# A reordered first stage, and recurrent gate products of split fp16 operands, in a one-core encoder step

### What is the reference?

```python
shift, scale, gate = adaln(c, mod_mix_w[l], mod_mix_b[l])   # silu(c) @ w + b
h = modulate(x, norm_mix_g[l], shift, scale)                # rmsnorm(x, g) * (1 + scale) + shift
q, k, v, rx, rg, ga, gb = jnp.split(h @ w_in[l], SPLIT_POINTS, axis=-1)
attn, k_new, v_new = mixer_a_prompt(q, k, v, rel_bias_table[l])    # band attention, relative bias
xc, cr_new = causal_dwconv(rx, cr_prev, rnn_conv_w[l], rnn_conv_b[l])
hseq, h_new = rg_lru(xc, h_prev, ...)
rnn = hseq * jax.nn.gelu(rg)
merged = sigmoid(ga) * (attn @ w_branch[l, :D_ATTN]) + sigmoid(gb) * (rnn @ w_branch[l, D_ATTN:])
x = x + gate[:, None, :] * (merged @ w_out[l])
# then a gated ConvFFN and a final rmsnorm

def rg_lru(x, h0, wa, ba, wx, bx, lam):          # 8 blocks of 64 channels
    xb = x.reshape(B, T, N_RNN_BLOCKS, RNN_BLOCK)
    r = sigmoid(einsum('btni,nij->btnj', xb, wa) + ba)
    ig = sigmoid(einsum('btni,nij->btnj', xb, wx) + bx)
    a = exp(-RG_C * r * softplus(-lam))
    u = sqrt(1 - a * a) * (ig * x)
    # hs[t] = a[t] * hs[t-1] + u[t]
```

### What was edited?

First stage: the bias band is stored by GpSimd after its last half-group, not after the eighth. The value weights are loaded, scaled and split in two halves of four blocks, with the second column group between the two loads, and some loads wait for others. A group's parts are made in the order 0, 7, 1, 5 (the first halves of both tiles, then the second halves) rather than 0, 1, 7, 5, and TensorE does blocks 0 to 3 of both tiles and then blocks 4 to 7 of both.

Rounds: the gate weights are loaded into `bufT`, split by ScalarE and VectorE into `gws`, and each convolved chunk is split into `xsp` by one more instruction on each of the two engines; a gate product is three fp16 products in place of one fp32 product. The scale is taken back in the tanh that reads it.

```diff
--- before.py
+++ after.py
@@ -88,6 +88,8 @@
+        xsp_lo = carve(at, WC, F16)[0]
         fhold, at = carve(at, 44 * 4)
@@ -132,7 +134,8 @@
         mst = at_(51207, 2 * WC, F16).rearrange("p (s t) -> p s t", s=2)
-        gw = at_(51560, 2 * P).rearrange("p (g m) -> p g m", g=2)
+        xsp = [at_(37687, WC, F16), xsp_lo]
+        gw, gws = bufT[:, 0:2 * P], at_(51560, 4 * P, F16).rearrange("p (s n) -> p s n", s=2)
         praw = [at_(37888, D), at_(38912, D)]
@@ -233,6 +236,8 @@
+        mod_first = sem("first_weights_or_crow")
         mod_filled = sem("mod_filled")
@@ -271,6 +276,8 @@
+        gw_hi, gw_lo, x_xhi, x_xlo = wv_hi, wv_split, n_hi, n_lo
         x_pad = sem("x_pad")
@@ -315,7 +322,7 @@
         m_stored = [sem(f"m_stored{i}") for i in range(2)]
-        crow_ready = crow_loaded = mod_first = sem("first_modulation_or_crow")
+        crow_ready = crow_loaded = wv_first = mod_first
         crow_sig = sem("crow_sig")
@@ -448,7 +455,7 @@
-        A_ORDER, B_ORDER = (0, 1, 7, 5), (3, 4, 2, 6)
+        A_ORDER, B_ORDER = (0, 7, 1, 5), (3, 4, 2, 6)
         N_SEQ = [("A", 0)] + [t for p in range(1, NP) for t in (("A", p), ("B", p - 1))] + [("B", NP - 1)]
@@ -523,14 +530,17 @@
             sp.wait_ge(mw_loaded[1], 16)
-            sp.dma_start(wv_raw, a["w_v"]).then_inc(wv_loaded, 16)
+            sp.dma_start(wv_raw[:, 0:4], a["w_v"][:, 0:4]).then_inc(wv_first, 16)
             column_group(0)
+            sp.wait_ge(mw_loaded[3], 16)
             column_group(1)
-            sp.wait_ge(mw_loaded[3], 16)
+            sp.dma_start(wv_raw[:, 4:8], a["w_v"][:, 4:8]).then_inc(wv_loaded, 16)
+            sp.wait_ge(xr_loaded[0], 16)
             token_tile(2)
...
             column_group(3)
+            sp.wait_ge(wv_loaded, 16)
             token_tile(4)
@@ -611,7 +621,8 @@
                         sp.wait_ge(x_gate, 2 * NS * j)
-                    sp.dma_start(gw, a["w_rgate"][j]).then_inc(gw_loaded, 16)
+                        sp.wait_ge(x_d2, 3 * NS * j)
+                    sp.dma_start(gw, a["w_rgate"][j].rearrange("p g m -> p (g m)")).then_inc(gw_loaded, 16)
                 if r and kind_of(r - 1) == GATES:
@@ -877,10 +888,9 @@
                 modulate0(e)
-                if e == 7:
-                    pool.dma_start(band_d.rearrange("q h n -> h q n"),
-                                   bass.AP(bias_d.tensor, P - 1, [[768, 8], [-1, P], [1, BAND]]))\
-                        .then_inc(band_stored, 16)
+            pool.dma_start(band_d.rearrange("q h n -> h q n"),
+                           bass.AP(bias_d.tensor, P - 1, [[768, 8], [-1, P], [1, BAND]]))\
+                .then_inc(band_stored, 16)
@@ -907,7 +917,7 @@
                 if n == 0:
-                    pool.wait_ge(crow_ready, 48 + 4)
+                    pool.wait_ge(crow_ready, 64 + 4)
                 else:
@@ -976,15 +986,15 @@
                 else:
-                    h = A_ORDER.index(c)
-                    if h % 2 == 0:
-                        act.wait_ge(n_mod, 2 * p + h // 2 + 1)
+                    h = int(c in (7, 5))
+                    if c in (0, 7):
+                        act.wait_ge(n_mod, 2 * p + h + 1)
                     else:
-                        act.wait_ge(n_modp, 2 + 2 * p + h // 2 + 1)
+                        act.wait_ge(n_modp, 2 + 2 * p + h + 1)
                 if p == 0 and c == 4:
...
                 if p == 0 and c == 6:
-                    act.wait_ge(wv_split, 1)
+                    act.wait_ge(wv_split, 2)
                 act.activation(part_of0(c, 0, p), block_of0(p, c), ACT.Copy).then_inc(n_hi, 1)
@@ -1004,21 +1014,26 @@
             mod_row(1)
-            act.wait_ge(wv_loaded, 16)
-            act.activation(wv[:, 0], wv_raw, ACT.Copy, scale=WSF).then_inc(wv_hi, 1)
+            act.wait_ge(wv_first, 32)
+            act.activation(wv[:, 0, 0:4], wv_raw[:, 0:4], ACT.Copy, scale=WSF).then_inc(wv_hi, 1)
             modulate0(0)
...
             mod_row(3)
+            act.wait_ge(wv_loaded, 16)
+            act.activation(wv[:, 0, 4:8], wv_raw[:, 4:8], ACT.Copy, scale=WSF).then_inc(wv_hi, 1)
             n = 0
             for p in range(NP):
-                for h in range(2):
-                    if p or h:
-                        modulate0(2 * p + h)
-                        high0(p, A_ORDER[2 * h])
-                    high0(p, A_ORDER[2 * h + 1])
+                if p:
+                    modulate0(2 * p)
+                    high0(p, 0)
+                modulate0(2 * p + 1)
+                for c in A_ORDER[1:3]:
+                    high0(p, c)
                 if p == 0:
-                    for t in token_tiles(1):
-                        squares0(t)
+                    squares0(2)
+                high0(p, 5)
+                if p == 0:
+                    squares0(3)
                     for t in token_tiles(1):
@@ -1136,15 +1151,25 @@
+            def gate_weights_hi(j):
+                act.wait_ge(gw_loaded, 16 * j + 32)
+                act.activation(gws[:, 0], gw, ACT.Copy, scale=WS).then_inc(gw_hi, 1)
...
+            def chunk_hi(j, s):
+                n, w = NS * j + s, chunk(s)[1]
+                act.wait_ge(x_conv, 3 * n + 3)
+                keep_above_zero(act, x_gate, 2 * n)
+                act.activation(xsp[0][:, 0:w], bufX[s % 2][:, 0:w], ACT.Copy, scale=XS).then_inc(x_xhi, 1)
...
                 cols = rowA[:, t0:t0 + w]
-                act.activation(cols, ps[:, 4, 0:w], ACT.Tanh, scale=0.5, bias=half_bias(0, j)).then_inc(x_act, 1)
+                act.activation(cols, ps[:, 4, 0:w], ACT.Tanh, scale=0.5 * CS, bias=half_bias(0, j)).then_inc(x_act, 1)
                 act.wait_ge(x_gate, 2 * n + 2)
                 keep_above_zero(act, x_d2, 3 * (n - 1))
-                act.activation(bufI[s % 2][:, 0:w], ps[:, 5, 0:w], ACT.Tanh, scale=0.5, bias=half_bias(1, j)).then_inc(x_act, 1)
+                act.activation(bufI[s % 2][:, 0:w], ps[:, 5, 0:w], ACT.Tanh, scale=0.5 * CS, bias=half_bias(1, j)).then_inc(x_act, 1)
                 act.wait_ge(x_act, 4 * n + 1)
@@ -1186,13 +1211,16 @@
                     rnn_hi(j, 1)
+                    chunk_hi(j, 2)
                 if i == 2:
...
                     rnn_hi(j, 4)
+                    chunk_hi(j, 5)
                 for q in range(3):
...
                 if i == 0:
+                    gate_weights_hi(j)
                     pads(j)
@@ -1204,12 +1232,17 @@
                     proj_hi(r + 1, 1)
+                if i == 0:
+                    chunk_hi(j, 0)
+                if i == 1:
+                    chunk_hi(j, 3)
                 for q in range(3):
...
                     gates(j, 0)
+                    chunk_hi(j, 1)
                 if i == 1:
@@ -1231,6 +1264,7 @@
                 if i == 1:
+                    chunk_hi(j, 4)
                     root(j, 3)
@@ -1311,7 +1345,7 @@
                 if g == 4:
-                    act.wait_ge(crow_loaded, 48)
+                    act.wait_ge(crow_loaded, 64)
                     act.wait_ge(th_stored[0], 32 * KT)
@@ -1720,16 +1754,21 @@
             first_coefficients(0)
-            for e in range(2):
-                normed0(e)
-            dve.wait_ge(wv_hi, 1)
-            dve.scalar_tensor_tensor(wv[:, 1], wv_raw, WSF, wv[:, 0], ALU.mult, ALU.subtract).then_inc(wv_split, 1)
...
+            def value_weights_lo(h):
+                dve.wait_ge(wv_hi, h + 1)
+                k = slice(4 * h, 4 * h + 4)
+                dve.scalar_tensor_tensor(wv[:, 1, k], wv_raw[:, k], WSF, wv[:, 0, k], ALU.mult, ALU.subtract)\
+                    .then_inc(wv_split, 1)
...
+            normed0(0)
+            value_weights_lo(0)
             for p in range(NP):
...
                     if p == 0 and c == 0:
+                        normed0(1)
                         first_coefficients(1)
+                        value_weights_lo(1)
                 if p == 0:
@@ -1843,6 +1882,16 @@
+            def gate_weights_lo(j):
+                dve.wait_ge(gw_hi, 2 + j + 1)
+                dve.scalar_tensor_tensor(gws[:, 1], gw, WS, gws[:, 0], ALU.mult, ALU.subtract).then_inc(gw_lo, 1)
...
+            def chunk_lo(j, s):
+                n, w = NS * j + s, chunk(s)[1]
+                dve.wait_ge(x_xhi, 8 * NP + n + 1)
+                dve.scalar_tensor_tensor(xsp[1][:, 0:w], bufX[s % 2][:, 0:w], XS, xsp[0][:, 0:w], ALU.mult, ALU.subtract)\
+                    .then_inc(x_xlo, 1)
@@ -1910,13 +1959,17 @@
                     rnn_lo(j, 1)
+                    chunk_lo(j, 2)
                 if i == 2:
...
                     rnn_lo(j, 4)
+                    chunk_lo(j, 5)
                 if i == 0:
+                    gate_weights_lo(j)
                     conv(j, 0)
+                    chunk_lo(j, 0)
                     conv(j, 1)
@@ -1928,8 +1981,11 @@
                         proj_lo(r + 1, c)
+                        if c == 0 and i == 1:
+                            chunk_lo(j, 3)
                 if i == 0:
                     recur1(j, 0)
```

(43 more changed lines are left out.)

### What did one profiled run look like?

One profiled execution on the slowest core, in us unless ns is written; L12 is line 12 of the kernel. 1 busy time (PEld: TensorE's weight loads), 2 busy tenths in 40 slices (PEclk: granted clock), 3 DMA queues, 4 the chain that ended last, 5 costly groups with the idle time before them and its releaser, 6 DMA issues.

```text
span 2769.8 us, 49106 instructions
## 1 busy us (share of the span) xinstructions
PE 2710.2 (98%) x19010; PEld 1818.2 (66%) x19010; DVE 1595.1 (58%) x3089; ACT 1291.0 (47%) x2468; POOL 312.7 (11%) x303
## 2 busy tenths in 40 slices
PE   7899999999999999999999999999999999999998
PEld 2466666666668887558996666666666666666665
DVE  5866464654646666776787777666777663211112
ACT  4866464745656664114556454454455452211111
POOL 2610000000017898000000000000000000000000
PEclk9999999999999999999999999999999999999999
DMA  8721222031284441566551111111111155222311
GB/s 281 217 78 60 100 76 102 24 106 70 98 217 118 119 176 51 217 217 178 132 137 47 62 62 46 62 52 56 62 62 47 60 196 176 79 92 89 97 43 42
DMA packets 214196, 291.09 MB, mean 105 GB/s; under 512 B 58688, under 2 KB 163136, under 8 KB 209296
## 3 DMA queue, kind: packets, MB, share of 16 engines
q1 hardware_dynamic: 204112, 277.44, 31.5%
q10 hardware_dynamic: 8848, 8.74, 0.9%
q0 software_dynamic: 1072, 2.65, 0.3%
HBM read 201.96 MB, written 89.46 MB: 105 GB/s over the span
## 4 chain that ended last, share of the span: by engine, by line
PE 86%; DMA 4%; DVE 4%; ACT 3%; issue 2%; POOL 1%; SPq 0%; DVEq 0%; ACTq 0%; POOLq 0%
PE ps L2467 72%; PE ps L2556 4%; PE ps L2543 3%; PE ps L2570 2%; PE ps L2532 2%; PE ps L2445 1%; DMA arena<-in_w_mod_rest 1%; DMA arena<-in_x_cols 1%; PE ps L2507 1%; ACT arena L1247 1%; POOL arena L874 1%; DMA arena<-in_w_mod 1%; ACT arena L1254 1%; DMA gates<-arena 1%; DVE arena L2047 0%
## 5 line engine op out<-in xcount | busy, mean ns | idle before, releaser
L2467 PE MATMUL ps<-arena 128*128 128x352 f16 (+1 forms) x15048 | 2087.9, 301 | 4.4 <-ACT arena L1417 1.5
L2467 PEld LDWEIGHTS ps<-arena 128*128 128x128 f16 x15048 | 1410.5, 97 | 682.0 <-issue 7.3
L2344 DVE SCALAR_TENSOR_TENSOR arena<-ps,arena 128x352 f32<-128x352 f32 (+1 forms) x64 | 29.9, 490 | 355.3 <-PE ps L2467 355.3
L1405 ACT ACTIVATE arena<-ps 128x352 f32<-128x352 f32 x264 | 119.6, 464 | 194.2 <-PE ps L2467 194.2
L1586 ACT ACTIVATE arena<-arena 128x352 f32<-128x352 f32 x48 | 23.8, 495 | 379.2 <-DVE arena L2344 379.2
L2570 PE MATMUL ps<-arena 128*128 128x424 f16 (+1 forms) x960 | 172.5, 341 | 3.0 <-DVE arena L2047 2.4
L2168 DVE SCALAR_TENSOR_TENSOR arena<-arena 128x512 f16<-128x512 f32 x154 | 103.7, 688 | 122.5 <-ACT arena L1369 122.5
L2556 PE MATMUL ps<-arena 128*128 128x64 f32 (+2 forms) x1200 | 148.0, 268 | 0.5 <-DVE arena L2011 0.5
L2570 PEld LDWEIGHTS ps<-arena 128*128 128x128 f16 x960 | 92.1, 97 | 82.9 <-DVE arena L2047 2.5
L1070 ACT ACTIVATE arena<-ps 128x352 f32<-128x352 f32 x192 | 83.0, 462 | 135.2 <-PE ps L2467 135.1
L2556 PEld LDWEIGHTS ps<-arena 128*128 128x128 f32 (+2 forms) x1200 | 142.0, 189 | 2.5 <-issue 0.6
(11 more groups left out here) (207 smaller groups left out, 2584.4 us busy)
## 6 DMA issues: line engine op xcount, KB each, us to landing
arena<-in_w_up SPq DMA_DIRECT2D x44, 512.0 KB, 3.9
ffn_hidden<-arena SPq DMA_DIRECT2D x44, 512.0 KB, 3.3
arena<-ffn_hidden SPq DMA_DIRECT2D x5, 3872.0 KB, 15.2
arena<-gates SPq DMA_DIRECT2D x8, 2112.0 KB, 9.8
arena<-in_w_proj SPq DMA_DIRECT2D x32, 512.0 KB, 4.6
gates<-arena SPq DMA_DIRECT2D x16, 1024.0 KB, 8.2
arena<-in_w_mod_rest SPq DMA_DIRECT2D x32, 512.0 KB, 4.9
arena<-in_w_down SPq DMA_DIRECT2D x7, 1408.0 KB, 6.9
```

Source lines behind the costliest of these rows:

```text
L1405: act.activation(fcp[(0, 1, 2, 0)[i]][q], ps[:, bank_of((0, 2, 3, 4)[i], q), 0:CF], ACT.Copy, scale=CSF)\
L2467: mm = pe.matmul(out, wt[:, k, wp, :], act_t[:, k, hp], start=(first and k == 0 and n == 0), stop=(last and k == K - 1 and n == 2), skip_g ...
```

### What were the times without the change?

| | before |
|---|---|
| time, median of 3 runs | 2776.89 us (2771.22 to 2779.85) |
| profiled execution: time, span | 2771.57 us, 2769.8 us |
| mean granted TensorE clock | 0.994 |
| PE busy | 2710.2 us (98%) |
| DVE busy | 1595.1 us (58%) |
| ACT busy | 1291.0 us (47%) |
| POOL busy | 312.7 us (11%) |
| chain that ended last | PE 86%, DMA 4%, DVE 4%, ACT 3% |

### What happened to the run time?

New time over old: 1.0042, so close to no change.

The change made the kernel slower: 2786.54 us (median of 8 runs, 2782.07 to 2791.44) against 2775.51 us before (8 runs, 2771.22 to 2781.73), a ratio of 1.0042 with a 95% interval of 1.0032 to 1.0052. The profiled execution took 2782.91 us, with a span of 2781.1 us and a mean granted clock of 0.991.

The account below looks back on a forecast made before the run. The prediction took TensorE, busy for 98% of the span, to bound the kernel. Its terms, -9 - 2 - 6.5 + 2.5 = -15 us, gave 2762 us, with a range of 2753 to 2773.

Parts of the forecast that it names:

- Step one: First stage: moving the band store later removes about 7 us of an 8.1 us gap and 2.8 us of slow group, about 9.
- Step two: Head of the first stage: half of the value weights' 4.33 us low part leaves the path to the first product, 2 us.
- Step three, TensorE's own work at the gates: Gate products in the rounds: a pair falls from 1.18 to 0.91 us, 6.5 us less over 24 pairs.
- Step three, the waits: Gates in the rounds: added instructions between convolution and product, and the first round's weight split, charged 2.5 us of waits.
- worst case: TensorE waits about 1 us at each of 24 gate pairs; ScalarE limits the first stage, keeping half its 11 us: 2789 us.

### Why was the prediction right in the first stage and wrong in the rounds?

**The main cause.** The kernel became 11.0 us slower (2786.54 against 2775.51) because the splits of the gate operands stand at places in the queues of ScalarE and VectorE where TensorE must wait for what is behind or ahead of them. Between the gate pair of chunk 4 (the two gate products of that piece of at most 353 tokens) and that of chunk 5 TensorE idles 2.5 us and then 1.6 to 2.9 us, in each of the four channel blocks, 18.5 us of waits against one of 1.3 before; the stretch is 18.9 us longer in all. With only the gate part of the change the kernel took 2791.95 us, 16.1 over before. With the whole change but the splits of chunks 3 and 4 placed later, the same instructions, the four waits of 2.5 us became 0.64, the stretches 7.1 us shorter in all and the time 6.6 us less; with those of chunks 2 and 5 directly behind their convolution, and those of chunks 3 and 4 at the change's places, the stretches became 3.4 us shorter and the time 4.4 less. So the place is shown as the cause of some 10.5 us of the 18.9, by two moves made one at a time; what they give together was not run.

The rest is in part the work itself. The convolution of chunk 5 comes a fixed time behind the landing of a gate row's store, for which VectorE waits 5.3 to 6.7 us in the change. From that landing to the gate pair it is 4.98 us before, 6.99 with the change and 6.12 with the splits directly behind the convolution: 0.87 of the 2.0 us that were added are the place, and 1.1 are the two splits of the chunk, about 0.5 us on each engine, which no place takes away. By this estimate the added work makes some 4.6 us over four blocks; no run shows it by itself, and what is left of the 18.9 us beyond it stays open.

**Step one, the band store's collision: right where it left.** The prediction held that the store of the bias band slowed the column loads, and that moving it would give about 9 us. In the change the gap of 8.1 us and the slow group are gone; with the band store alone put back, a column load took 16.27 us again, the gap returned, and the first stage ended at 152.86 us instead of 142.31: 10.5 us. The same kernel took 6.1 us more than the change, not 10.5 (with the intervals of both it is not clear of noise); its entry to the rounds had the old length of 21.50 us, as the store no longer disturbed the place it had moved to.

**What step one left out: where the store moved to.** It took 17 to 20 us wherever it stood, and behind the last half-group it met the store of the last value tile, which then took 7.2 us to land instead of 2.3. ScalarE waits for that landing with two weight splits, and the copies that TensorE waits for, behind it in its queue:

```profile
out_v_sample<-arena SPq DMA_DIRECT2D x1, 128.0 KB, 7.2
...
154.58 1.15 ACT L1062 ACTIVATE arena<-arena 128x512 f16<-128x512 f32 x2 [7.78 <-DMA out_v_sample<-arena]
```

TensorE idled 3.0 us and then ran at a lower clock; the entry to the rounds became 4.75 us longer. With the store held until the first gate pair, the entry had its old length of 21.50 us, and the kernel took 4.4 us less. The prediction counted the gain of taking the transfer away and no price for putting it down.

**Step two, the value weights in halves, about 2 us: right in kind, smaller in size.** The first value product started at 40.02 us instead of 44.43, but the second group at 58.11 instead of 62.21, behind a wait of 2.88 us on VectorE and at a lower clock, so that by the fifth group 1.8 us were left (93.39 against 95.23). With the band store put back the stage ended at 152.86 us against 154.06 before, so the halves and the new order gave 1.2 us. First stage in all: 11 us forecast, 11.75 measured, a closeness that owes something to luck, as the store's part was 10.5 for 9 and the halves' 1.2 for 2. The first-stage part by itself made the kernel 8.5 us faster (ratio 0.9968), with a wait of 2.2 us at the same entry to the rounds.

**Step three, TensorE's own work at the gates: right.** Forecast 1.18 to 0.91 us for a pair; measured 0.90, as the marks 168.56 and 169.46 of the trace show. This saved 24 x 0.28 = 6.7 us. By the Trainium skill, "FP8 and Floating Point Precision", section TensorE Precision Notes, an fp32 product takes four passes through the array; 4 x 353 columns at 2.4 GHz are an estimate of 0.59 us, and the trace agrees with 1.18 us for the pair.

**Step three, the waits: this is the step that failed.** The prediction charged 2.5 us for all 24 pairs; 17.2 us more than before were measured (18.5 less 1.3). Its own worst case put 1 us on every pair, which was wrong as well: ahead of 20 of the 24 pairs TensorE waits for nothing, and all of it lies in four stretches. Of the 26.3 us between the forecast (-15) and the difference of the two traces (+11.3), these waits make 14.7, the entry to the rounds 4.75 and products at a lower clock in the rounds 4.9, which the prediction put at nothing; 2.1 lie behind the rounds, without a cause shown. Two readings of the trace before would have told. First, slack: ScalarE began the last evacuation of the second round at 234.13 us, and TensorE asked for it at 235.19, with the first copy done at about 234.6. That is 0.6 us of slack in the densest stretch, with two instructions more on each engine to go ahead of it. Second, the pair of chunk 5 already waited 1.30 us for the convolution in the first block, and in the second block VectorE had finished its convolution at 409.94 for a product at 410.36, 0.4 us of slack; what is put behind the convolution there beyond that comes out as a wait. The mean load of ScalarE (47%) and VectorE (58%) said nothing of either.

**How 0.5 us of work became 2.5 us of wait.** The high part of chunk 4 waited 1.81 us for VectorE's convolution, and the square root of chunk 3, which needed nothing of it, stood behind:

```profile
222.86 0.50 ACT L1162 ACTIVATE arena<-arena 128x353 f16<-128x353 f32 x1 [1.81 <-DVE arena L1882]
```

Chunk 3's had done the same 13 us earlier (1.28 us). ScalarE's evacuations then came 2.9 us later against TensorE's work than before (13.7 us behind the start of the products after chunk 3's pair, 10.9 before). The Trainium skill, "TensorE: Matmul & The Clock Gate", section "Architectural detail: the array is 16× 32×32, not 1× 128×128", states that the queues of ScalarE and VectorE are strictly first in, first out; the row above agrees. With the root ahead of chunk 4's high part, and the copies ahead of chunk 3's, TensorE's wait fell to 0.64 us.

**The clock: a follower that adds to the loss.** Behind the idle stretches the granted clock fell for some microseconds. In the change's trace this cost 1.6 us at the entry to the rounds (72 products in 12.49 us for 10.92) and 1.5, 1.7 and 1.7 us in three of the four blocks, 6.5 us in all; before, the granted clock was 1.00 all through the rounds. Windows of the change's trace at the entry to the rounds (stretch, length, PE and PEld busy, DVE, ACT, POOL, then PEclk, DMA share, GB/s):

```profile
156.00:158.00 2.00, 1.77 (x7) 0.96 (x8) 1.90 (x5) 0.79 (x3) 0.00 (x0) 0.52 0.27 31
158.00:160.00 2.00, 2.00 (x10) 1.14 (x9) 0.00 (x0) 0.20 (x1) 0.00 (x0) 0.63 0.84 332
160.00:162.00 2.00, 2.00 (x16) 1.26 (x15) 0.00 (x0) 0.67 (x2) 0.00 (x0) 1.00 0.59 227
```

0.52 of full speed is about the 1.2 GHz level: 7 and 10 products started in the two slow windows of 2 us, and 16 in the next, at 2.4 GHz. The Trainium skill, "TensorE: Matmul & The Clock Gate", section "What's actually happening", states that the slow state is the default one and that activity releases it; the trace agrees, as each of these stretches follows idle time. The fp16 gate products themselves do not draw the clock down: with the same products, and the splits of chunks 3 and 4 placed later, the trace has no lower clock in the rounds behind their entry.

### What carries over to other kernels?

When operands must be prepared by other engines ahead of a product, read the slack of each place in each queue (when that engine finished, when TensorE asked) and not the engines' mean load, and put an instruction that waits behind everything in its queue that does not. When a wait has shrunk, look whether the engine that waited only came later, at a lower clock for one; the length of the whole stretch tells. When a large transfer is moved off one stage, look at what is in flight where it lands, above all at small stores whose completion an engine waits for in order. Two parts of a change with independent effects are worth timing apart: here one part gained 8.5 us and the other lost 16.1, and together they read as a loss of 11.0.

### What did the runs show of the hardware that was not expected?

Behind idle time of 2.5 us the granted clock fell in some places and not in others. Behind the same wait of 2.50 us the 108 products took 16.27 us in the first three channel blocks and 17.95 in the fourth, and the pair of chunk 5 took 1.91 us in the first block and 1.05 in the others. Windows around the fourth:

```profile
700.00:715.00 15.00, 12.79 (x86) 8.05 (x84) 12.02 (x27) 12.25 (x19) 0.00 (x0) 1.00 0.04 12
715.00:717.00 2.00, 1.70 (x8) 1.02 (x9) 0.90 (x2) 2.00 (x7) 0.00 (x0) 0.72 0.00 0
717.00:719.00 2.00, 2.00 (x8) 1.06 (x7) 0.82 (x3) 2.00 (x5) 0.00 (x0) 0.50 0.32 31
```

With the splits of chunks 2 and 5 moved, the same wait was followed by the slow clock in three blocks of four. This goes with the scatter of the change's runs, where the fastest (2782.07 us) had a mean granted clock of 0.992 and the slowest (2791.44 us) one of 0.987. The first-stage part alone, which has no such waits, ran at 0.996 in its profiled execution, and its ten runs lay within 4.6 us. That the clock makes the scatter is not shown: the kernel before has no such waits in the rounds either, and 29 of its runs spread over 17 us.
